# One loop of 48 rounds with a conditional body for the middle tiles of a mixture-of-experts stage, and 14 head rounds written out

## The chip, the cores and the metric

The kernel runs on one core of one Trainium2 chip. The metric is device time in microseconds (us), here the median of three runs of the kernel before: 1566.41 us (1562.13 to 1570.34). Engines are named as in the profile: PE is TensorE's matmul part, PEld its weight load, DVE is VectorE, ACT is ScalarE, POOL is GpSimd, SP is SyncE. Each engine has a sequencer of its own, which runs branches, register arithmetic and waits, and hands the rest to the engine.

## The reference, cut to what matters

One layer of a decoder is computed for 272 prompt positions (16 learned ones and 256 given) and 32 sample positions. First comes a mixer (a depthwise convolution branch and a gated delta rule branch), then a mixture of experts over the 288 tokens that are kept:

```
logits = xn @ w_router + b_router;  gates = softmax(top 4 of 32)
for each expert e, for the tokens that chose it:
    hmid = x @ w_up[e] + b_up[e]                 # 1024 -> 2048
    hg = min(hmid[:, :1024], 7);  hl = clip(hmid[:, 1024:], -7, 7)
    y += gate * ((hg * sigmoid(1.702 hg) * (hl + 1)) @ w_down[e] + b_down[e])
```

and a last RMSNorm. All is float32. An expert's weights are 8 MB for `w_up` and 4 MB for `w_down`; there are 32 experts.

## The kernel before

The first 550 us are the mixer and the router. Only the stage after it, with the experts, is touched.

**Tiles.** The tokens of an expert are cut into tiles of 32 (`SL`). Every expert has at least one tile; `nx` further tiles (at most `XB` = 35) are counted at run time. With these inputs `nx` is 19, so there are 51 tiles; which expert tile b belongs to comes from tables that DVE writes into `info_i` (lines 2318 to 2336): `info_i[b+1]` is the count that the arrival semaphores of this tile's expert must have reached.

**One step, `tile_step(b)`, on four engines.** PE: the bias (`up_bias`, L1273), the first four of eight chunks of `w_up` (`up`, L1287), the gathering of the next tile's tokens (L1255), a transpose (L1264), all eight chunks of `w_down` for the tile before (`down`, L1299), the last four chunks of `w_up` (L1287), and a second transpose (L1264). ACT copies and takes the sigmoid, and stores the finished tile (L1726, four DMAs). DVE clamps and multiplies (L2353 to L2362), takes the result of `down` (L2368) and compares positions for a coming tile. POOL adds up the choice matrices (L665 to L675). At the start of a step PE reads two counts from `info_i` (`landed_for`, line 1308).

**Weights.** SP loads them in one loop over the experts (lines 468 to 475): chunk k of `w_up` of the next expert goes out once PE has used chunk k in the last tile of this expert, then the eight chunks of `w_down` in the same manner. There is one buffer for each chunk, so the loads are never more than one expert ahead. SP's program waits in this order and the change leaves it alone.

**Order of the tiles.** Tiles 0 and 1 are written out. Tiles 2 to 15 (`HEAD` = 16) are one loop of 14 rounds on each engine. Then come 12 rounds (`MID`): each reads the number of its first tile from `info_i`, does it, and runs an inner loop of three rounds (`EXTRA`) in which a condition decides on one further tile. With `nx` = 19 the rounds 0 to 6 have three tiles and one skipped inner round, the rounds 7 to 11 two tiles and two skipped inner rounds: 31 tiles, and 17 skips. The last four tiles (47 to 50) are written out, with the combination of the results in between.

**Experts and tiles with these inputs**, read from the times at which SP issues: tiles {2,3}, {4}, {5}, {6,7}, {8,9}, {10,11}, {12,13,14}, {15,16}, {17,18}, {19,20}, {21}, {22,23}, {24}, {25,26}, {27}, {28}, {29,30}, {31,32}, {33}, {34,35}, {36,37}, {38,39}, {40}, {41,42}, {43}, {44}, {45,46}, {47,48}, {49}, {50}. First tiles of a middle round are 16, 19, 22, 25, 28, 31, 34, 37 (each but 16 after one skip; round 7 begins with 37), then 39, 41, 43, 45 (each after two skips); tile 47 follows two skips too.

Of the kernel before, what the change touches and what calls it, by code (L numbers as in the profile page):

```python
# [14 lines left out]
I32 = mybir.dt.int32  # L15
# [32 lines left out]
EXTRA = -(-XB // MID)  # L48
O_MID = 1 + NT + NE
# [65 lines left out]
def build(nc, a):  # L115
    ctx = ExitStack()
    with ctx:
# [51 lines left out]
        info_i = small(O_MID + MID, I32)  # L169
# [112 lines left out]
        info = temps[0:1, 2464:2464 + O_MID + MID]  # L282
        extra = temps[0:1, 2464 + O_MID + MID:2464 + O_MID + (1 + EXTRA) * MID].rearrange("p (i j) -> p i j", j=EXTRA)
# [203 lines left out]
        def _(pool):  # L487
# [173 lines left out]
            def selected(b):  # L661

                if not first(b):
                    pool.wait_ge(s["bias_used"], b)
                gt_(sel[0:NE * G], qsel[0:NE * G], selcol[0:NE * G, bass.ds(b, 1)].to_broadcast((NE * G, P)), ALU.mult  # L665
                    ).then_inc(s["sel_ready"], 1)

            def choose(b):

                pool.wait_ge(s["p_ready"], b)  # L670
                pool.wait_ge(s["match_ready"], b)
                gt_(psum2, peq[:, :, 0:2, :], peq[:, :, 2:4, :], ALU.add).then_inc(s["match_used"], 1)  # L672
# [33 lines left out]
            with pool.Fori(2, HEAD) as b:  # L706
# [3 lines left out]
            with pool.Fori(0, MID) as i:  # L710
                b = pool.value_load(info_i[0:1, bass.ds(i + O_MID, 1)], min_val=0, max_val=XB + MID) + HEAD
                choose(b)
                selected(b)
                with pool.Fori(0, EXTRA) as j:
                    with pool.If(i + j * MID < nx):
                        choose(b + j + 1)
                        selected(b + j + 1)
# [14 lines left out]
        def _(pe):  # L732
# [642 lines left out]
            with pe.Fori(2, HEAD) as b:  # L1375
                tile_step(b)
# [3 lines left out]
            with pe.Fori(0, MID) as i:  # L1380
                b = pe.value_load(info_i[0:1, bass.ds(i + O_MID, 1)], min_val=0, max_val=XB + MID) + HEAD
                tile_step(b)
                with pe.Fori(0, EXTRA) as j:
                    with pe.If(i + j * MID < nx):
                        tile_step(b + j + 1)
# [31 lines left out]
        def _(act):  # L1417
# [321 lines left out]
            with act.Fori(2, HEAD) as b:  # L1739
                tile_step(b)  # L1740
            nx = act.value_load(info_i[0:1, 0:1], min_val=0, max_val=XB)
            with act.Fori(0, MID) as i:
                b = act.value_load(info_i[0:1, bass.ds(i + O_MID, 1)], min_val=0, max_val=XB + MID) + HEAD
                tile_step(b)
                with act.Fori(0, EXTRA) as j:
                    with act.If(i + j * MID < nx):
                        tile_step(b + j + 1)
# [22 lines left out]
        def _(dve):  # L1770
# [607 lines left out]
            with dve.Fori(2, HEAD) as b:  # L2378
                tile_step(b)
# [3 lines left out]
            with dve.Fori(0, MID) as i:  # L2383
                b = dve.value_load(info_i[0:1, bass.ds(i + O_MID, 1)], min_val=0, max_val=XB + MID) + HEAD
                tile_step(b)
                with dve.Fori(0, EXTRA) as j:
                    with dve.If(i + j * MID < nx):
                        tile_step(b + j + 1)
# [79 lines left out]
```

## Time and profile before

| what | value |
|---|---|
| median of three runs | 1566.41 us (1562.13 to 1570.34) |
| the profiled execution: its own span | 1565.7 us (the median is 0.7 us above it) |
| PE busy | 1300.1 us, 83% |
| DVE, ACT, POOL busy | 530.9, 209.8, 225.4 us |
| mean granted clock of TensorE | 0.928 |
| DMA over the span | 480.52 MB, mean 307 GB/s |
| matmul records of a tile: L1287, L1299, L1255, L1273, L1264 | 64, 64, 24, 2, 4 (each with a weight load) |
| instruction queue q8 | 33 packets, 0.54 MB |

How to read it: the expert stage begins near 550 us. Its weights are 403 MB, which the DMA queues move at about 418 GB/s when they are never idle. So the first thing to look for is where they are idle, and what holds them there. Times of rows are microseconds from the start of the span.

### The profile page before, as it was taken

The numbers are of one execution on the slowest core, as the hardware profiler recorded it, in microseconds if no ns is written. First come the engines' busy times: TensorE is split into PE (matmuls) and PEld (weight loads), VectorE is DVE, ScalarE is ACT, GpSimd is POOL, SyncE is SP. The second block draws the span as 40 slices with busy tenths as digits, with TensorE's granted clock in tenths as the row PEclk, the third lists the DMA queues.
The fourth block names the chain that finished last, engine by engine and source line by source line (L and its number), as shares of the span: only waits on it lengthen the run. The fifth ranks groups of instructions, "written<-read, shape, count | busy, mean of one in ns | idle before, by whom it ended". The sixth has DMA issues, their size and how long they took to land.

```text
span 1565.7 us, 30929 instructions
## 1 busy us (share of the span) xinstructions
PE 1300.1 (83%) x11087; PEld 697.0 (45%) x11088; DVE 530.9 (34%) x1344; ACT 209.8 (13%) x561; POOL 225.4 (14%) x349
## 2 busy tenths in 40 slices
PE   7999999999898977669998996695796886857865
PEld 5778777778786532223443332231232332312322
DVE  2999756643573251111211111111111111111155
ACT  2111232414240210000000000000000000000001
POOL 2008700124220010000100000000010000001320
PEclk9999999999999998779999997898898998978987
DMA  7586455204037789999978999999999999999996
GB/s 186 125 267 158 101 128 143 86 9 109 1 119 230 279 364 419 420 410 416 419 290 357 405 417 418 419 419 416 419 419 417 406 390 412 418 417 419 418 372 237
DMA packets 147329, 480.52 MB, mean 307 GB/s; under 512 B 15438, under 2 KB 76118, under 8 KB 114471
## 3 DMA queue, kind: packets, MB, share of 16 engines
q1 hardware_dynamic: 135695, 463.37, 77.3%
q0 software_dynamic: 2560, 10.29, 1.6%
q10 hardware_dynamic: 9024, 6.17, 1.2%
q8 instruction: 33, 0.54, 0.1%
q14 instruction: 17, 0.14, 0.0%
HBM read 462.42 MB, written 18.21 MB: 307 GB/s over the span
## 4 chain that ended last, share of the span: by engine, by line
PE 59%; DMA 17%; DVE 8%; issue 6%; SPq 3%; POOL 3%; ACT 2%; DVEq 1%; POOLq 0%
PE bank L1287 17%; DMA arena<-in_w_up 16%; PE bank L1299 10%; PE bank L782 9%; PE bank L1255 5%; PE bank L1273 3%; DVE acc L1826 3%; PE bank L1174 2%; PE bank L1182 2%; PE bank L865 2%; POOL acc L548 2%; SPq L447 2%; SPq L450 1%; PE bank L1082 1%; POOL temps L545 1%
## 5 line engine op out<-in xcount | busy, mean ns | idle before, releaser
L1287 PE MATMUL bank<-arena,gate 128*32 128x512 f32 x3264 | 420.0, 643 | 125.4 <-DMA arena<-in_w_up 124.8
L1287 PEld LDWEIGHTS bank<-arena,gate 128*32 128x32 f32 x3264 | 103.9, 113 | 395.8 <-issue 270.7
L782 PE MATMUL bank<-arena 128*128 128x304 f32 (+1 forms) x1024 | 263.9, 420 | 3.7 <-DMA arena<-in_w_in 2.2
L2368 DVE COPY gate<-bank 128x256 f32<-128x256 f32 x46 | 19.6, 425 | 634.9 <-PE bank L1299 634.9
L782 PEld LDWEIGHTS bank<-arena 128*128 128x128 f32 x1024 | 196.9, 193 | 68.2 <-ACT zs L1497 3.1
L1299 PE MATMUL bank<-arena,gate 128*32 128x256 f32 x3264 | 190.5, 384 | 30.9 <-ACT gate L1717 29.3
L1299 PEld LDWEIGHTS bank<-arena,gate 128*32 128x32 f32 x3264 | 112.4, 111 | 96.7 <-issue 27.1
L1826 DVE SCALAR_TENSOR_TENSOR acc<-arena,pcol,acc x240 | 126.3, 609 | 0.1
L672 POOL TENSOR_TENSOR qkv<-qkv 128x192 f32<-128x192 f32 x46 | 29.4, 639 | 613.3 <-DVE qkv L2312 613.3
L1273 PE MATMUL bank<-qkv 128*128 128x512 f32 x102 | 59.5, 666 | 49.9 <-DVE gate L2354 23.4
L1255 PE MATMUL bank<-qkv 128*32 128x256 f32 (+1 forms) x1224 | 87.2, 401 | 2.0 <-POOL qkv L675 1.2
L1713 ACT ACTIVATE gate<-bank 128x256 f32<-128x256 f32 x51 | 19.6, 384 | 499.2 <-PE bank L1255 499.2
L1721 ACT ACTIVATE gate<-gate 128x256 f32<-128x256 f32 x51 | 21.3, 417 | 412.0 <-DVE gate L2353 412.0
L1255 PEld LDWEIGHTS bank<-qkv 128*32 128x32 f32 (+1 forms) x1224 | 35.7, 113 | 69.5 <-issue 59.1
L2353 DVE TENSOR_SCALAR gate<-bank 128x256 f32<-128x256 f32 x51 | 21.7, 425 | 113.8 <-PE bank L1287 113.8
L665 POOL TENSOR_TENSOR qkv<-qkv 128x128 f32<-128x128 f32 x51 | 20.4, 401 | 273.1 <-PE bank L1273 175.0
L1264 PEld LDWEIGHTS bank<-ident,gate 128*128 128x128 f32 x204 | 20.5, 141 | 63.3 <-issue 60.6
L1264 PE MATMUL bank<-ident,gate 128*128 128x128 f32 x204 | 44.9, 302 | 1.7 <-DVE gate L2362 1.2
L1273 PEld LDWEIGHTS bank<-qkv 128*128 128x128 f32 x102 | 15.6, 192 | 61.5 <-DVE gate L2354 30.7
L1826 DVE SCALAR_TENSOR_TENSOR qkv<-arena,pcol,qkv 128x272 f32 (+3 forms) x144 | 42.4, 372 | 0.0
L643 POOL TENSOR_TENSOR temps<-arena,lmask 128x1024 f32<-128x1024 f32 x12 | 28.4, 2364 | 47.6 <-PE bank L1082 36.7
L1174 PE MATMUL bank<-qkv,arena 128*128 128x288 f32 x128 | 32.7, 419 | 1.8 <-DVE qkv L2072 1.8
(424 smaller groups left out, 1169.7 us busy)
## 6 DMA issues: line engine op xcount, KB each, us to landing
arena<-in_w_up SPq DMA_DIRECT2D x256, 1024.0 KB, 12.7
arena<-in_w_down SPq DMA_DIRECT2D x256, 512.0 KB, 8.6
arena<-in_w_in SPq DMA_DIRECT2D x32, 1024.0 KB, 10.4
y_d<-gate ACTq DMA_DIRECT2D x188, 32.0 KB, 4.9
y_d<-gate POOLq DMA_DIRECT2D x1, 4608.0 KB, 28.3
arena<-in_w_conf_out SPq DMA_DIRECT2D x4, 1024.0 KB, 5.1
arena<-in_state_dn_S SPq DMA_DIRECT2D x8, 512.0 KB, 7.3
arena<-in_w_dn_out SPq DMA_DIRECT2D x1, 4096.0 KB, 15.2
```

What stands on the lines that cost most here:

```text
L447: sp.dma_start(wup[k], w_up_v[:, e, k, :]).then_inc(up_in[k], 16)
L548: nc.gpsimd.tensor_tensor(conf_samples, conf_samples, samp, ALU.add).then_inc(s["samp_chain"], 1)
L782: last = mm(bank[2 * (j % 2) + f][:, 0:cols.stop - cols.start], wring[:, slot, k, P * half:P * (half + 1)], rhs[:, k, cols], start=(k == 0 ...
L865: last = mm(bank[7][:, 0:N2], wring[:, j, k, P * f:P * (f + 1)], acc[:, k, TS], start=(k == 0), stop=(k == KC - 1))
L1174: last = mm(bank[m % 2][:, 0:N2], proj[:, k, P * m:P * (m + 1)], qkv[:, k, TS], start=(k == 0), stop=(k == KC - 1))
L1182: last = mm(bk[0:128, :], gate[:, k, h_cols(c)], wout[:, k, HALF * f:HALF * (f + 1)], start=(k == 0), stop=(k == KC - 1))
L1255: last = mm(bank[0][SL * q:SL * (q + 1), 0:W], pmat[0:HROWS[c], c, :], xn2[0:HROWS[c], c, W * q:W * (q + 1)], start=(c == 0), stop=(c == 2 ...
L1264: last = nc.tensor.transpose(dst[:, P * i:P * (i + 1)], src[:, P * i:P * (i + 1)], ident[:])
L1273: last = mm(bank[2][:], sel[0:NE * G], flat, start=True, stop=False, skip_group_check=True)
L1287: last = mm(hidden(q)[v], xgT[:, i, SL * q0:SL * (q0 + 1)], parts(wup[k], q)[v], start=False, stop=(k == KC - 1), skip_group_check=True)
L1299: last = mm(bank[6][SL * q:SL * (q + 1), 0:W], actT[:, i, SL * q0:SL * (q0 + 1)], wdn[k][:, W * q:W * (q + 1)], start=(k == 0), stop=(k == ...
L1826: last = stt(out, src(tap), weight(tap), out, ALU.mult, ALU.add)
```

## The change

The 14 rounds of the head loop become 14 written-out steps on PE, ACT, DVE and POOL, with the tile number as a constant. The 12 rounds with their inner loops become one loop of 48 rounds (`SLOTS`). Each round reads a number `nth` from `info_i`; zero means that the round does nothing, otherwise `nth + 15` is the tile. The order of tiles is the same, 31 rounds do a tile and 17 don't. DVE writes the table of 48 numbers in place of the one of 12, with a running sum.

```diff
-            with pe.Fori(2, HEAD) as b:
+            for b in range(2, HEAD):
                 tile_step(b)
             turn_gates()
             pe.wait_ge(s["mask_ready"], 3)
             nx = pe.value_load(info_i[0:1, 0:1], min_val=0, max_val=XB)
-            with pe.Fori(0, MID) as i:
-                b = pe.value_load(info_i[0:1, bass.ds(i + O_MID, 1)], min_val=0, max_val=XB + MID) + HEAD
-                tile_step(b)
-                with pe.Fori(0, EXTRA) as j:
-                    with pe.If(i + j * MID < nx):
-                        tile_step(b + j + 1)
+            with pe.Fori(0, SLOTS) as m:
+                nth = pe.value_load(info_i[0:1, bass.ds(m + O_MID, 1)], min_val=0, max_val=XB + MID)
+                with pe.If(nth > 0):
+                    b = nth + (HEAD - 1)
+                    tile_step(b)
```

The same on ACT, DVE and POOL (there with `choose(b)` and `selected(b)` in place of `tile_step(b)`). The table on DVE:

```diff
-            for j in range(EXTRA):
-                last = v.tensor_scalar(extra[:, :, j], iota_t[0:1, 0:MID], 0.0, None, ALU.mult)
+            for j in range(1 + EXTRA):
+                last = v.tensor_scalar(rank.rearrange("p (i j) -> p i j", i=MID)[:, :, j], iota_t[0:1, 0:MID],
+                                       info[:, 0:1], float(MID * (j - 1)), ALU.subtract, ALU.add)
             then(last)
-            for j in range(EXTRA):
-                last = v.tensor_scalar(extra[:, :, j], extra[:, :, j], info[:, 0:1], -float(MID * j), ALU.add, ALU.add)
-            then(last)
-            then(v.tensor_scalar(extra, extra, 0.0, None, ALU.max))
-            then(v.tensor_tensor(extra, extra, iota_t[0:1, 0:MID].unsqueeze(2).to_broadcast((1, MID, EXTRA)), ALU.min))
-            then(v.tensor_reduce(info[:, O_MID:O_MID + MID].unsqueeze(2), extra, AX.X, ALU.add))
-            then(v.tensor_tensor(info[:, O_MID:O_MID + MID], info[:, O_MID:O_MID + MID], iota_t[0:1, 0:MID], ALU.add))
-            v.tensor_copy(info_i[0:1, O_MID:O_MID + MID], info[:, O_MID:O_MID + MID])
+            then(v.tensor_scalar(rank, rank, 0.0, None, ALU.is_lt))
+            then(v.tensor_tensor_scan(runs, rank, ones[0:1, 0:SLOTS], -1.0, ALU.add, ALU.add))
+            then(v.tensor_tensor(runs, runs, iota_t[0:1, 0:SLOTS], ALU.subtract))
+            then(v.tensor_tensor(info[:, O_MID:O_MID + SLOTS], runs, rank, ALU.mult))
+            v.tensor_copy(info_i[0:1, O_MID:O_MID + SLOTS], info[:, O_MID:O_MID + SLOTS])
```

## Rows read from the trace of the kernel before

**Rows 1.** The page's part 4: the chain that ended last, by line.
```profile
PE bank L1287 17%; DMA arena<-in_w_up 16%; PE bank L1299 10%; PE bank L782 9%; PE bank L1255 5%; PE bank L1273 3%; DVE acc L1826 3%; PE bank L1174 2%; PE bank L1182 2%; PE bank L865 2%; POOL acc L548 2%; SPq L447 2%; SPq L450 1%; PE bank L1082 1%; POOL temps L545 1%
```

**Rows 2.** Windows, expert stage: stretch, length, busy by engine, clock, DMA share, GB/s.
```profile
562.00:803.00 241.00, 192.10 (x1990) 74.36 (x1982) 41.58 (x125) 14.41 (x39) 18.36 (x40) 0.90 1.02 417
803.00:853.00 50.00, 42.13 (x456) 17.85 (x459) 9.08 (x25) 3.22 (x9) 4.15 (x9) 0.97 0.69 271
853.00:1245.00 392.00, 307.64 (x3287) 112.92 (x3276) 59.92 (x166) 23.85 (x63) 28.67 (x62) 0.90 1.02 417
1245.00:1300.00 55.00, 48.19 (x500) 18.80 (x504) 9.76 (x27) 3.50 (x10) 4.55 (x10) 0.94 0.98 384
1300.00:1495.00 195.00, 143.39 (x1464) 52.70 (x1460) 29.45 (x82) 11.09 (x29) 28.80 (x47) 0.89 1.02 418
1495.00:1551.00 56.00, 40.67 (x408) 13.76 (x396) 29.20 (x51) 4.64 (x10) 5.30 (x5) 0.85 0.91 348
```

**Rows 3.** Timeline of PE, head: start, us, line, [idle before, and who ended it].
```profile
574.55 3.66 PE L1299 MATMUL bank<-arena,gate 128*32 128x256 f32 x64 [0.47 <-ACT gate L1717]
...
593.07 1.93 PE L1287 MATMUL bank<-arena,gate 128*32 128x512 f32 x8 [9.42 <-DMA arena<-in_w_up]
...
743.13 3.66 PE L1299 MATMUL bank<-arena,gate 128*32 128x256 f32 x64 [0.66 <-ACT gate L1717]
...
781.33 1.13 PE L1273 MATMUL bank<-qkv 128*128 128x512 f32 x2 [0.50 <-DVE gate L2354]
...
796.62 1.12 PE L1273 MATMUL bank<-qkv 128*128 128x512 f32 x2 [0.67 <-DVE gate L2354]
```

**Rows 4.** Landing time of the one `w_up` chunk issued at 780.6 (line 447).
```profile
DMA to landing us min/median/max: 13.8/13.8/13.8
```

**Rows 5.** Timeline of SP's queue: issues of weight loads.
```profile
814.06 12.47 SPq L447 DMA_DIRECT2D arena<-in_w_up  x8
...
850.65 13.05 SPq L447 DMA_DIRECT2D arena<-in_w_up  x8
...
1364.83 4.13 SPq L450 DMA_DIRECT2D arena<-in_w_down  x8
```

**Rows 6.** DMA queues 846 to 880: packets, MB, share of 16 engines.
```profile
q8 instruction: 3, 0.05, 0.5%
```

**Rows 7.** DMA queues 880 to 1440 (beside it only q10, the stores).
```profile
q1 hardware_dynamic: 41994, 228.57, 99.5%
```

**Rows 8.** PE's sequencer, lines 1381 and 1383: count, ns min/median/max, first and last start.
```profile
L1381 PEldq TENSOR_LOAD <-misc x12: 298/305/328, 844.3 to 1402.1; - x12
L1381 PEldq FUSED_REGOPS  x12: 151/162/173, 844.7 to 1402.5; - x12
L1381 PEldq SEQ_ASSERT  x12: 18/18/18, 844.9 to 1402.7; - x12
...
L1383 PEldq COMPARE_BRANCH  x33: 86/217/232, 875.3 to 1401.5; - x33
```

**Rows 9.** Timeline of PE, middle tiles.
```profile
846.73 2.07 PE L1273 MATMUL bank<-qkv 128*128 128x512 f32 x2 [4.85 <-issue]
...
870.40 3.66 PE L1299 MATMUL bank<-arena,gate 128*32 128x256 f32 x64 [0.47 <-ACT gate L1717]
...
893.68 1.12 PE L1273 MATMUL bank<-qkv 128*128 128x512 f32 x2 [0.88 <-DVE gate L2354]
...
1247.11 2.07 PE L1273 MATMUL bank<-qkv 128*128 128x512 f32 x2 [2.60 <-issue]
...
1281.33 1.12 PE L1273 MATMUL bank<-qkv 128*128 128x512 f32 x2 [1.91 <-DVE gate L2359]
...
1356.86 1.12 PE L1273 MATMUL bank<-qkv 128*128 128x512 f32 x2 [1.66 <-DVE gate L2359]
...
1448.46 1.12 PE L1273 MATMUL bank<-qkv 128*128 128x512 f32 x2 [0.77 <-DVE gate L2354]
```

**Rows 10.** Timeline of DVE, last tiles.
```profile
1483.48 0.42 DVE L2415 COPY gate<-bank 128x256 f32<-128x256 f32 x1 [17.62 <-remote]
```

More of the change, by code:

```diff
@@ L48 @@
 EXTRA = -(-XB // MID)
+SLOTS = MID * (1 + EXTRA)
 O_MID = 1 + NT + NE
@@ L168, in build @@
         iota_e = iota_t[:, 0:NE]
-        info_i = small(O_MID + MID, I32)
+        info_i = small(O_MID + SLOTS, I32)
         brt = small(32)
@@ L281, in build @@
         thr = temps[:, 2456:2457]
-        info = temps[0:1, 2464:2464 + O_MID + MID]
-        extra = temps[0:1, 2464 + O_MID + MID:2464 + O_MID + (1 + EXTRA) * MID].rearrange("p (i j) -> p i j", j=EXTRA)
+        info = temps[0:1, 2464:2464 + O_MID + SLOTS]
+        rank, runs = (temps[0:1, 2464 + O_MID + SLOTS * i:2464 + O_MID + SLOTS * (i + 1)] for i in (1, 2))
         tcmp = zs[:, :, :].rearrange("p k n -> p (k n)")[:, 0:(NT + 1) * NE].rearrange("p (t e) -> p t e", e=NE)
@@ L705, in _ @@
             selected(1)
-            with pool.Fori(2, HEAD) as b:
+            for b in range(2, HEAD):
                 choose(b)
@@ L709, in _ @@
             nx = pool.value_load(info_i[0:1, 0:1], min_val=0, max_val=XB)
[L710 to L717, printed above, removed]
+            with pool.Fori(0, SLOTS) as m:
+                nth = pool.value_load(info_i[0:1, bass.ds(m + O_MID, 1)], min_val=0, max_val=XB + MID)
+                with pool.If(nth > 0):
+                    b = nth + (HEAD - 1)
+                    choose(b)
+                    selected(b)
             for i in range(3):
@@ L1374, in _ @@
             tile_step(1)
-            with pe.Fori(2, HEAD) as b:
+            for b in range(2, HEAD):
                 tile_step(b)
@@ L1379, in _ @@
             nx = pe.value_load(info_i[0:1, 0:1], min_val=0, max_val=XB)
-            with pe.Fori(0, MID) as i:
-                b = pe.value_load(info_i[0:1, bass.ds(i + O_MID, 1)], min_val=0, max_val=XB + MID) + HEAD
-                tile_step(b)
-                with pe.Fori(0, EXTRA) as j:
-                    with pe.If(i + j * MID < nx):
-                        tile_step(b + j + 1)
+            with pe.Fori(0, SLOTS) as m:
+                nth = pe.value_load(info_i[0:1, bass.ds(m + O_MID, 1)], min_val=0, max_val=XB + MID)
+                with pe.If(nth > 0):
+                    b = nth + (HEAD - 1)
+                    tile_step(b)
             for i in range(LAST):
@@ L1738, in _ @@
             tile_step(1)
-            with act.Fori(2, HEAD) as b:
+            for b in range(2, HEAD):
                 tile_step(b)
             nx = act.value_load(info_i[0:1, 0:1], min_val=0, max_val=XB)
[L1742 to L1747, printed above, removed]
+            with act.Fori(0, SLOTS) as m:
+                nth = act.value_load(info_i[0:1, bass.ds(m + O_MID, 1)], min_val=0, max_val=XB + MID)
+                with act.If(nth > 0):
+                    b = nth + (HEAD - 1)
+                    tile_step(b)
             for i in range(LAST):
@@ L2377, in _ @@
             tile_step(1)
-            with dve.Fori(2, HEAD) as b:
+            for b in range(2, HEAD):
                 tile_step(b)
@@ L2382, in _ @@
             nx = dve.value_load(info_i[0:1, 0:1], min_val=0, max_val=XB)
[L2383 to L2388, printed above, removed]
+            with dve.Fori(0, SLOTS) as m:
+                nth = dve.value_load(info_i[0:1, bass.ds(m + O_MID, 1)], min_val=0, max_val=XB + MID)
+                with dve.If(nth > 0):
+                    b = nth + (HEAD - 1)
+                    tile_step(b)
             def add_tile(i, c, out):
```

## The prediction

> **What bounds the kernel now.** I read the chain of waits first [rows 1]. Its two largest lines are PE's `up` matmuls (17%) and the landing of `w_up` (16%), so the expert stage changes between the two, and an average says nothing of a gain. Next I read windows of that stage [rows 2]. The queues run at 417 or 418 GB/s with a share of 1.02 in three stretches: 562 to 803, 853 to 1245 and 1300 to 1495. There the loads set the time and PE waits. They fall below that in three others. Against 418 GB/s, 803 to 853 loses 50 x (1 - 271/418) = 17.6 us, 1245 to 1300 loses 55 x (1 - 384/418) = 4.5 us, and 1495 to 1551 loses 56 x (1 - 348/418) = 9.4 us. Only what PE does just before and in those three places moves the end. All else is given back at the next wait for a load, as the 9.42 us before 593.07 shows [rows 3].
>
> PE's own pace I read from its timeline. A head tile takes 796.62 - 781.33 = 15.29 us, a little over the usual 15.12 because its start was late by 0.17 (idle 0.67 in place of 0.50) [rows 3]. Two tiles of an expert so take about as long as its 12.6 MB at 417 GB/s, 30.2 us. With two tiles to an expert the margin is thin, and a three-tile expert, {12,13,14}, empties the queue.
>
> **Part 1: the head written out.** Tile 1 is written out already. Its wait ahead of `down` costs 0.47 us of idle, that of a tile in the head loop 0.66 [rows 3]: the tile number is a constant, and no sum is made between the arrival and the first matmul. So 0.19 us goes for each head tile. Fourteen tiles would give 2.7 us, but not all can be kept. The last `w_up` chunk for tile 12 was issued at 780.6 and landed 13.8 us later, at 794.4 [rows 4]. PE uses it at 794.7 or so (tile 13 starts at 796.62, less two transposes and the 1 us of the chunk), which leaves PE 0.3 us there. Whatever tiles 2 to 12 save beyond 0.3 is spent waiting for this chunk. What stays: 0.3, the late start of tile 13 (0.17, as the branch and its arithmetic go), and 0.19 each at tiles 13, 14 and 15, in all 1.0 us, of which some 0.8 lies ahead of the issue at 814.06 that ends the first gap [rows 5]. At the change to the middle PE idles 4.85 us [rows 9] and its next load issue is that of 850.65. This stall is made of a wait for DVE's copy and then of reading `nx`, the tile number and two counts, one after the other. The new loop reads the same and adds a branch and a sum, by the lengths of rows 8 about 0.2. So 0.8 to 1.0 less 0.2 to 0.3 would be kept; as the 0.3 of slack at that chunk is read to a tenth or two at best, I book a saving of 0.5 us for part 1. Bounds: 0 to 2.9 (all fourteen, and the late start).
>
> **Part 2: code to be fetched.** Between 846 and 880 three instruction packets were fetched, 0.05 MB and 0.5% of 16 x 34 us, so 2.7 us of one DMA engine's time, 0.9 each [rows 6]. That window is the first round of the middle loop, which has two bodies: at most 24 KB of code for PE in a body. After it, from 880 to 1440, there is no instruction packet at all [rows 7], so both bodies stay on chip for all the rounds. Thirteen more bodies are up to 312 KB, or 19 packets, 17 us of one DMA engine. If they are spread over the 16 engines that is 1.1 us of loading; an engine that gets one more than its share holds a chunk's landing back by 0.9. Up to tile 12 about three quarters of it fall. I take 0.8 us late at the chunk of 794.4; bounds 0 and 17 (all on one engine, which then is the slowest part of every chunk).
>
> The Trainium skill ("Runtime: NRT & Kernel Launch", Instruction fetch mechanics) says that a taken branch to a page outside a two-page window forces a fetch before execution goes on, and that kernels therefore prefer full unrolling. By that rule each of the 14 back edges of the head costs a fetch, at least the 0.9 of a packet: 12.6 us to be gained. The row without any q8 packet in 560 us of looping [rows 7] speaks against it here.
>
> **Part 3: DVE's table.** It replaces 11 tiny operations with 9, a few tenths of a microsecond less, ahead of tile 1. The wait of 9.42 us for a load at 593.07 hides either sign [rows 3]. If that cover were gone, it would be worth under 0.5. Price: 0.
>
> **Part 4: the middle loop.** PE's sequencer must read the tile number in every round now. One read is a load of 0.305, arithmetic of 0.162 and an assertion of 0.018 [rows 8], with some 0.06 between instructions (below), 0.67 us. The old skip had two branches (0.217 each for a taken one) and two pieces of arithmetic; two skips against one cost 1.91 - 0.88 = 1.03 or 1.66 - 0.88 = 0.78 of visible idle [rows 9], so a skip is about 0.8, which also gives the 0.06. A new skip is 0.8 + 0.67 = 1.5, and each tile's own round is longer by 0.67.
>
> The sequencer runs ahead of the matmuls, so part is hidden. A tile after no skip shows the 0.50 of DVE's clamping and has slack. A first tile of a round after one skip does about 1.5 us more sequencer work than that and shows 0.88, 0.38 beyond, so the slack is 1.1. The added 0.67 fits in it and leaves 0.45. Hence after the change: no skip 0.50 (as now), one skip 0.5 + 1.5 - 0.45 = 1.5 (now 0.88), two skips 3.0 (now 1.91 or 1.66). Where the sequencer was held to the last chunk's landing it has no lead: the 2.60 before 1247.11 becomes 3.2 [rows 9]. In addition the second and third tiles of a round now add up their number ahead of `down`, as first ones do: 0.66 in place of 0.47 [rows 3, 9].
>
> What decides: queued behind the late PE are SP's loads. From 853 to 1245 an expert's first chunk is issued well ahead of the time at which its queue would run dry, and the worst added delay, 1 to 2 us for {19,20} and {29,30}, fits. So 0 there. Three places don't:
> - 1245 to 1300, where every delay empties the queue. Tile 37 starts 0.6 later, tile 38 adds 0.19, tile 39 (two skips, 1281.33) adds 1.2. Sum 2.0.
> - Tile 43 (1356.86): tile 42 adds about 1.0 after a held sequencer (0.67, part of which was slack, and 0.19 at `down`), tile 43 1.3. The `w_down` issue at 1364.83 [rows 5] is then 2.3 late; the eight loads ahead of it last until about 1369, and a load needs some 4 us to land. That hides 1.8 and leaves 0.5.
> - The tail. From the last wait for a load (tile 45) on, PE sets the pace: tile 46 adds 0.19, tile 47 (two skips and the exit, idle 0.77 now [rows 9]) 1.1. The 17.62 us before DVE's copy at 1483.48 [rows 10] belong to POOL's fetches, which start after the store of tile 46, so they move along rather than absorb it. Sum 1.3.
>
> The other engines run the same rounds. ACT, DVE and POOL each have some 4 to 10 us free between the end of a step and the next arrival, against 3 us for two skips and a round. Price 0; if ACT's cover were gone, 1 us for each of the five tiles after two skips.
>
> **Part 5: the clock.** After 4.85 us idle the first matmuls took 2.07 in place of 1.12: the granted clock fell to the lower level (1.2 GHz), and so did it after 2.60. After 1.91 and 1.66 it had not [rows 9]. Idles of 3.0 us now come before tiles 39 and 43. A fall costs 0.95 us at L1273 by these rows. The first chunks after it are slow too; I put them at 0.65, an estimate, so 1.6. I take half of one as reaching the end, 0.8; bounds 0 and 3.2.
>
> **Sum.** -0.5 + 0.8 + 0 + 2.0 + 0.5 + 1.3 + 0.8 = +4.9 us. On the profiled span, 1565.7, that is 1570.6. The median of the runs lies 0.7 above that span, so 1571.3, in round numbers 1571.
>
> **Rivals.**
> - *Faster, by the head.* All that the head saves is kept (2.9), because the chunk of 794.4 isn't what PE ran against, and the skips are hidden by a sequencer that runs further ahead. Price -2.9 and, at most, the 1 us of part 3 and of a shorter change: about 1563. For it: 0.66 against 0.47. Against it: 1.66 and 1.91 show that skips aren't hidden now. It decides once the middle adds less than 2.9. Chance 0.15.
> - *Fetches at branches (the rule named in part 2).* 12.6 us gained and 4.9 lost, 1559. Chance 0.03.
> - *The skips cost more.* The clock falls before tiles 39, 43 and 47 and stays down through the four chunks of `up` that follow. These take twice the 1.0 us of a chunk for as long as it stays down, up to 1.8 us more. Three falls at 0.95 + 1.8, 8.2, instead of the 0.8: +7.4, which gives 1578.7. For it: the fall after 2.60. Chance 0.2.
> - *Fetches on one DMA engine.* Three quarters of 17 us instead of 0.8: 1583. Against it: little, as no row names the engine of a packet; but the stretch 562 to 803, the first rounds of the head loop in it, ran at the same 417 as the one without fetches [rows 2, 7]. Chance 0.05.
> - The forecast's own case has 0.57.
>
> **Numbers.** What a measurement can tell from no change is about 0.5%, 7.8 us, so 1558.6 to 1574.2. The forecast's case lies inside with nine parts of ten, as does the head's; the third and the fourth rival are slower. That gives faster 0.03, same 0.74, slower 0.23. The range goes from the head's rival to the dearer skips: 1562 to 1579.
>
> **What would show it.** The wait before L1299 in the head 0.47; load issues at 814 and 850.6 within 1 us of now; about 50 packets on q8 in place of 33, all but a few before 850; the idle before tile 39 near 3.0 and the stretch 1245 to 1300 at less than 384 GB/s; 853 to 1245 as long as now. It is wrong if the first gap after 803 moves by more than 2 us, if loads slow down in the head, or if tile 39's idle stays under 2.

## The result, and the profile after

The changed kernel takes 1575.48 us (median of 20 runs, 1571.22 to 1579.41), the kernel before 1566.41 (20 runs, 1561.01 to 1575.78). The ratio is 1.0054 with an interval of 1.004 to 1.0068: 9 us slower, where 4.9 were forecast. It lies inside the range of 1562 to 1579, and just beyond the 7.8 us (0.5%) that the prediction named as its bound of "no change", to which it had given 0.74.

From the page of the changed kernel: its span, the busy time of each engine, the instruction queue and the chain by line. The lines of the code have moved by one: L1272 is the bias, L1286 `up`, L1298 `down`, L448 and L451 are SP's loads.

```profile
span 1576.4 us, 30926 instructions
...
PE 1310.9 (83%) x11087; PEld 701.4 (44%) x11088; DVE 530.8 (34%) x1342; ACT 209.7 (13%) x561; POOL 225.3 (14%) x349
...
q8 instruction: 49, 0.80, 0.2%
```

PE does the same number of matmuls in 10.8 us more busy time (1300.1 before): part of that is the same work at a lower clock, as the rows below show (the mean granted clock was 0.918, 0.928 before). The 16 packets more on q8 are the 13 bodies written out. The spans differ by 10.7 us. About 2 of these can't be put down to the change: the last `w_up` chunk of {2,3}, before which only one head tile has run differently, landed at 610.3 before and at 612.3 after. In the twelve profiles used here this landing lies between 610.0 and 611.7 where PE's head is a loop, and anywhere from 608.8 (e2) to 613.0 (e4) where it is written out. So times are compared below from there on.

Windows of the expert stage of the changed kernel, same stretches and columns as [rows 2]:

```profile
562.00:803.00 241.00, 190.01 (x1968) 65.56 (x1968) 42.53 (x125) 14.46 (x38) 18.35 (x40) 0.89 1.02 416
803.00:853.00 50.00, 42.33 (x469) 16.24 (x465) 9.07 (x25) 3.42 (x9) 4.15 (x9) 0.97 0.73 285
853.00:1245.00 392.00, 311.00 (x3282) 123.54 (x3278) 58.26 (x161) 23.48 (x62) 27.69 (x60) 0.89 1.01 413
1245.00:1300.00 55.00, 46.84 (x498) 18.74 (x494) 9.60 (x27) 3.42 (x9) 4.74 (x10) 0.94 0.98 382
1300.00:1495.00 195.00, 145.99 (x1444) 55.11 (x1436) 25.50 (x70) 11.06 (x29) 26.88 (x44) 0.87 1.00 407
1495.00:1551.00 56.00, 41.88 (x366) 13.71 (x362) 29.02 (x50) 2.77 (x7) 8.02 (x10) 0.76 0.93 362
```

The windows stand still while the work moves later, so the second one holds less of the gap and the third a piece of it (413 in place of 417). The new loss is in the fifth: 407 GB/s where it was 418. 195 x (1 - 407/418) is 5.1 us of loading that a full queue would have done; before there was none. Cut finer, 3.0 us of it fall between 1370 and 1380 (292 GB/s), at tile 43, where the forecast had put only 0.5. From 1300 to 1320 it is 1.4, mostly the gap of the fourth window that has moved across its end, and from 1460 to 1480 it is 1.3.

Timeline of PE of the changed kernel; the first two are of the head, then tiles 16, 19, 37, 39, 43 and 47 [rows 3, 9]:

```profile
775.72 3.66 PE L1298 MATMUL bank<-arena,gate 128*32 128x256 f32 x64 [0.47 <-ACT gate L1715]
783.78 1.10 PE L1272 MATMUL bank<-qkv 128*128 128x512 f32 x2 [0.60 <-DVE gate L2349]
...
849.27 2.07 PE L1272 MATMUL bank<-qkv 128*128 128x512 f32 x2 [5.05 <-issue]
...
897.00 1.12 PE L1272 MATMUL bank<-qkv 128*128 128x512 f32 x2 [1.31 <-DVE gate L2354]
...
1250.88 1.12 PE L1272 MATMUL bank<-qkv 128*128 128x512 f32 x2 [2.41 <-issue]
...
1285.51 1.60 PE L1272 MATMUL bank<-qkv 128*128 128x512 f32 x2 [3.26 <-issue]
...
1364.42 2.00 PE L1272 MATMUL bank<-qkv 128*128 128x512 f32 x2 [2.75 <-issue]
...
1458.33 1.12 PE L1272 MATMUL bank<-qkv 128*128 128x512 f32 x2 [1.67 <-DVE gate L2354]
```

Most idles are close to those forecast: 1.31 after one skip (1.5 forecast, 0.88 before), 3.26 and 2.75 after two (3.0 forecast, 1.91 and 1.66 before), 1.67 at tile 47 (0.77 before). One is not: before tile 37, 3.2 were forecast and the row has 2.41, less than the 2.60 of before. Where it says `issue`, PE had its data and its sequencer was still reading and branching. The durations behind them tell of the clock: 1.60 and 2.00 in place of 1.12. Every middle tile has the same instructions between L1272 and its first matmul of `down`. Where none of them waits for a load, this distance is 7.15 us at the higher level of the clock (2.4 GHz) and about 8.8 when the clock falls to the lower (1.2 GHz) at its start. Tiles 39 and 43 took 7.15 before and take 8.79 now. The granted clock (the third number from the right, 1.00 is 2.4 GHz) behind the start of tile 43, changed kernel and then kernel before:

```profile
1365.00:1367.00 2.00, 2.00 (x6) 0.20 (x8) 0.00 (x0) 0.00 (x0) 0.39 (x1) 0.50 1.02 421
```

```profile
1358.00:1360.00 2.00, 2.00 (x20) 0.58 (x24) 0.00 (x0) 0.00 (x0) 0.40 (x1) 1.00 1.01 416
```

The chain that ended last, changed kernel, around tile 43 (start, us, what):

```profile
1362.37 0.42 DVE gate L2354
1362.80 1.63 issue
1364.42 2.00 PE bank L1272 x2
1366.42 4.33 PE bank L1286 x32
...
1373.21 3.66 PE bank L1298 x64
```

Here the chain runs through PE. SP's timeline of the changed kernel, the same issues as [rows 5]:

```profile
816.73 12.26 SPq L448 DMA_DIRECT2D arena<-in_w_up  x8
...
853.15 12.46 SPq L448 DMA_DIRECT2D arena<-in_w_up  x8
...
1374.04 5.21 SPq L451 DMA_DIRECT2D arena<-in_w_down  x8
```

The first two are 2.7 and 2.5 us later than in [rows 5], the third 9.2.

**Where the time went.** The landing of an expert's last `w_up` chunk is a mark by which the stage can be cut up. The table has distances between such landings, in us, from one profile of each kernel. Its last three columns are the distance from L1272 to `down` at tiles 37, 39 and 43, 7.15 where the clock did not fall. The kernels named e1 to e10 are those of the experiments below. Stretch A runs from {6,7} to {12,13,14}, B from {36,37} to {40}, C from {41,42} to {44}, D from {45,46} to {50}; "13-16" is from the start of tile 13 to that of tile 16.

```
kernel                    A    13-16    B     C      D    tile 37  39    43
before                   92.3   50.1   65.1  61.1  109.8   9.93   7.15  7.15
after                    93.5   49.8   66.9  64.1  112.2   8.79   8.79  8.79
e1_head_loop             92.1   50.2   66.1  63.9  111.0   8.85   8.83  8.79
e2_head_out              93.5   49.7   65.9  61.6  107.9   8.79   8.85  8.85
e3_run_bound             93.5   48.9   61.4  61.1  109.8   7.15   7.15  7.16
e4_slots36               93.6   49.9   62.0  61.8  111.7   7.15   8.79  7.15
e5_bound_loop            92.1   49.3   61.4  61.1  107.1   7.15   7.15  7.15
e6_warm_skips            93.5   49.8   67.6  64.5  111.2   8.79   8.79  8.85
e7_pe_old_nest           93.6   49.7   64.5  61.1  107.8   8.85   7.15  7.15
e8_head_out_not_pe       92.1   50.1   64.4  61.1  108.7   7.15   8.84  7.15
e9_warm_wide             93.5   50.5   64.9  63.2  112.7   7.18   7.15  7.15
e10_late_wait            92.0   45.3   61.4  61.1  106.9   7.16   7.15  7.19
```

From the landing of {2,3} to that of {50}, after against before, beside what the forecast had booked there:

```
stretch                     forecast   measured
{2,3} to {12,13,14}           +0.3       +0.9     (parts 1 and 2)
{12,13,14} to {36,37}          0         +0.4
B                             +2.0       +1.8
{40} to {41,42}                0         +0.3
C                             +0.5       +3.0
{44} to {45,46}                0          0
D                             +1.3       +2.4
clock, booked apart           +0.8        -       (within B and C)
sum                           +4.9       +8.8
```

The medians differ by 9.1, so little is outside of these stretches. D differs by up to 2 us between kernels with the same code in it (107.8 to 109.8 with the old middle loop), so of its 2.4 no more than the sign and the rough size can be trusted; A, B and C repeat far better.

### The profile page after: what moved, and what is told of

Its sections match the earlier page's. It is cut to its first block, busy times and chain, and to the rows that moved or that the text cites. A ratio compares the mean times of both kernels' runs of the same rounds, so it can differ in the third digit from the quotient of the medians.

```text
span 1576.4 us, 30926 instructions
## 1 busy us (share of the span) xinstructions
PE 1310.9 (83%) x11087; PEld 701.4 (44%) x11088; DVE 530.8 (34%) x1342; ACT 209.7 (13%) x561; POOL 225.3 (14%) x349
## 4 chain that ended last, share of the span: by engine, by line
PE 65%; DMA 20%; DVE 5%; SPq 4%; issue 4%; ACT 2%; POOL 0%; DVEq 0%; POOLq 0%
PE bank L1286 18%; DMA arena<-in_w_up 16%; PE bank L781 14%; PE bank L1298 10%; PE bank L1254 5%; DMA arena<-in_w_in 3%; PE bank L1272 3%; PE bank L1173 2%; PE bank L1181 2%; PE bank L864 2%; SPq L451 1%; PE bank L1081 1%; PE bank L1092 1%; ACT gate L1715 1%; SPq L448 1%
## 5 line engine op out<-in xcount | busy, mean ns | idle before, releaser
L1286 PE MATMUL bank<-arena,gate 128*32 128x512 f32 x3264 | 429.8, 657 | 115.8 <-DMA arena<-in_w_up 115.3
L1286 PEld LDWEIGHTS bank<-arena,gate 128*32 128x32 f32 x3264 | 106.7, 115 | 393.6 <-issue 278.7
L1298 PE MATMUL bank<-arena,gate 128*32 128x256 f32 x3264 | 189.0, 383 | 31.2 <-ACT gate L1715 30.3
L1298 PEld LDWEIGHTS bank<-arena,gate 128*32 128x32 f32 x3264 | 114.1, 110 | 93.8 <-issue 30.3
L1272 PE MATMUL bank<-qkv 128*128 128x512 f32 x102 | 61.1, 683 | 56.1 <-issue 21.9
L1272 PEld LDWEIGHTS bank<-qkv 128*128 128x128 f32 x102 | 15.7, 194 | 67.3 <-issue 36.9
```

What stands on the lines that cost most here:

```text
L1272: last = mm(bank[2][:], sel[0:NE * G], flat, start=True, stop=False, skip_group_check=True)
L1286: last = mm(hidden(q)[v], xgT[:, i, SL * q0:SL * (q0 + 1)], parts(wup[k], q)[v], start=False, stop=(k == KC - 1), skip_group_check=True)
L1298: last = mm(bank[6][SL * q:SL * (q + 1), 0:W], actT[:, i, SL * q0:SL * (q0 + 1)], wdn[k][:, W * q:W * (q + 1)], start=(k == 0), stop=(k == ...
```

## The experiments

My theory: nearly all of the loss is in the middle loop on PE, whose sequencer reads the table once for each of 48 rounds; the written-out head costs a little by its code fetches. The rival: the head's code makes the difference; a third: other engines than PE.

**The middle alone.** The head loop kept on all engines, the 48 rounds as in the change.

```diff
-            for b in range(2, HEAD):
+            with pe.Fori(2, HEAD) as b:       # and on ACT, DVE, POOL
                 tile_step(b)
```

> The change with its head loop kept: only the loop of 48 rounds is new. Theory (the loss is in the middle loop: a table read in every round, dearer skips, and the clock that falls in their idle): nearly all of the loss stays, 1572 to 1576 us against 1566.4 before, and the last up chunk of the experts in the head lands as early as before. Rival (the written-out head costs as much, by its instruction fetches): 1567 to 1570 us.

Measured: 1575.16 us, ratio 1.0062 (1.0048 to 1.0076). The middle alone loses all that the change loses, by the medians. B and C are longer than before by 1.0 and 2.8 us, and the clock falls at tiles 39 and 43 as in the changed kernel.

**The head alone.** The kernel before, with its 14 head rounds written out.

```diff
-            with pe.Fori(2, HEAD) as b:       # and on ACT, DVE, POOL
+            for b in range(2, HEAD):
                 tile_step(b)
```

> The kernel before with only the head's 14 rounds written out. Theory: 1565 to 1568 us, with about 16 more packets on the instruction queue, 1 to 1.5 us of lateness at the loads of the head, part of it given back by 0.19 us a tile. Rival (the fetches are the loss): 1571 us or more.

Measured: 1567.92 us, ratio 1.002 (1.0006 to 1.0033), 1.8 us slower. The two effects, 9.1 and 1.8, add up to 10.9 where the change has 9.1; the intervals are about 2 us to each side, so that agrees. The DMA queues of this kernel from 615 to 830 (columns: packets, MB, share of 16 engines):

```profile
q8 instruction: 16, 0.26, 0.5%
```

Sixteen packets, of the page's 50, take 0.5% of 16 x 215 us, 17 us of one DMA engine, while the queues are full. The next experiment says whose they are.

**Which engine's head.** The kernel before, with the head written out on ACT, DVE and POOL, and looped on PE.

```diff
 # kernel before; ACT, DVE and POOL:
-            with act.Fori(2, HEAD) as b:
+            for b in range(2, HEAD):
                 tile_step(b)
 # PE keeps:  with pe.Fori(2, HEAD) as b
```

> The kernel before with the head written out on ACT, DVE and POOL, and PE's head kept as a loop. Theory (the cost of the written-out head is the fetching of PE's code): 33 packets on the first instruction queue, the last up chunk of expert {12,13,14} lands 184 us after that of {2,3} as before, and 1565 to 1567 us. Rival (the other engines' code or timing is it): that distance 1 us longer, and 1567 to 1569 us, as with all four written out.

Measured: 1568.77 us, ratio 1.0008 (0.999 to 1.0026): no difference that can be told. The median lies above the 1565 to 1567 that I had expected and inside the range of the rival, so the time doesn't decide; the distance and the packets do. From the landing of {2,3} to that of {12,13,14} it is 183.6 us (184.1 before, 185.2 in e2). The page's line for the instruction queue of this kernel:

```profile
q8 instruction: 33, 0.54, 0.1%
```

There are 33 packets as before, and none at all from 615 to 830. So the 16 are PE's. (A second instruction queue, q14, has 3 small packets more than before, 20 in place of 17, 0.02 MB: the code of the other engines.) Their price is stretch A: 93.5 or 93.6 us in all seven kernels whose PE has the head written out, 92.0 to 92.3 in all five in which it is a loop. That is 1.2 to 1.6 us.

**Only PE's middle undone.** The changed kernel, with the old two loops back on PE only, and both tables.

```diff
-            with pe.Fori(0, SLOTS) as m:
-                nth = pe.value_load(info_i[0:1, bass.ds(m + O_MID, 1)], min_val=0, max_val=XB + MID)
-                with pe.If(nth > 0):
-                    b = nth + (HEAD - 1)
-                    tile_step(b)
+            with pe.Fori(0, MID) as i:
+                b = pe.value_load(info_i[0:1, bass.ds(i + (O_MID + SLOTS), 1)], min_val=0, max_val=XB + MID) + HEAD
+                tile_step(b)
+                with pe.Fori(0, EXTRA) as j:
+                    with pe.If(i + j * MID < nx):
+                        tile_step(b + j + 1)
```

> The change, but PE alone runs its middle tiles in the old nest of 12 rounds with an inner loop, from the old table, which DVE writes beside the new one. The other three engines run the 48 rounds. Theory (the loss of the middle is PE's sequencer, the others have time to spare): as the kernel before with the head written out, 1566 to 1569 us. Rival (ACT, DVE or POOL is late after two skips): 1572 us or more.

Measured: 1568.89 us, ratio 1.0018 (1.0001 to 1.0034), the value of the head alone. The window from 1245 to 1300 and, in PE's timeline, tiles 39 and 43 of this kernel (its L1275 is the bias):

```profile
1245.00:1300.00 55.00, 47.64 (x506) 18.60 (x502) 10.56 (x29) 3.83 (x10) 5.27 (x12) 0.97 1.01 401
```

```profile
1283.25 1.12 PE L1275 MATMUL bank<-qkv 128*128 128x512 f32 x2 [1.72 <-DVE gate L2369]
...
1359.43 1.12 PE L1275 MATMUL bank<-qkv 128*128 128x512 f32 x2 [1.66 <-DVE gate L2369]
```

ACT, DVE and POOL run the 48 rounds here, and the idles of PE, C and the time are those of the old loop. Price 0 for the three other engines holds; the middle's loss is PE's sequencer.

**Fewer skips.** 36 rounds in place of 48, so 5 skips in place of 17, and never two in a row. The table then has room for `nx` up to 24 only, not 35; the inputs have 19.

```diff
-EXTRA = -(-XB // MID)
+EXTRA = 2
```

> The change with 36 rounds in place of 48 (two extra tiles a round of twelve at most, enough for these inputs): 12 of the 17 skipped rounds go, the table read in every round stays. Theory (skips are what costs): tiles 39, 41, 43, 45 and 47 come after one skip, the others after none; no fall of the clock there, 1563 to 1568 us. Rival (the read in every round costs by itself): 1573 us or more.

Measured: 1568.98 us, ratio 1.0027 (1.0013 to 1.004): 6.5 us less than the change by the medians, 4.2 by the ratios, and just above what was expected. Its interval overlaps that of e2 (1.0006 to 1.0033), which has the same head and the old middle: reading the table in each round costs little by itself, and the loss is in the rounds that read and do nothing. Tiles 39, 42 and 43 of this kernel:

```profile
1281.62 1.83 PE L1272 MATMUL bank<-qkv 128*128 128x512 f32 x2 [2.41 <-issue]
...
1343.29 2.05 PE L1272 MATMUL bank<-qkv 128*128 128x512 f32 x2 [1.62 <-DVE gate L2354]
...
1360.84 1.12 PE L1272 MATMUL bank<-qkv 128*128 128x512 f32 x2 [1.30 <-DVE gate L2354]
```

One skip gives 1.30 (the 1.31 of the changed kernel's tile 19), and C comes down from 64.1 to 61.8. Before tile 39 one skip gave 2.41 this time, as it has a load to wait for just before and the sequencer was held to it, and the clock fell once more. It fell at tile 42 too, after only 1.62 (8.79 to `down`), against the "no fall" that I had expected.

**No skips.** One loop to a bound known at run time: nothing to read and nothing to skip. First with the head written out, then with the head loop.

```diff
-            with pe.Fori(0, SLOTS) as m:
-                nth = pe.value_load(info_i[0:1, bass.ds(m + O_MID, 1)], min_val=0, max_val=XB + MID)
-                with pe.If(nth > 0):
-                    b = nth + (HEAD - 1)
-                    tile_step(b)
+            with pe.Fori(HEAD, nx + (NE - LAST)) as b:    # and on ACT, DVE, POOL
+                tile_step(b)
```

> The change, but the middle loop runs over exactly the tiles there are: its bound is the count read at run time, its variable is the tile, and there is no table read, no condition and no skipped round. Theory: every middle tile starts like one after no skip (idle 0.5 us before L1272), no fall of the clock before tiles 39 and 43, so 1558 to 1563 us, under both kernels. Rival (the head's fetches are the loss, the middle was hidden): 1568 us or more.

> The loop with a bound read at run time as in the third experiment, and the head's 14 rounds kept as a loop, so that nothing more is fetched than before. Theory (the middle gains some 4 us without skips, the head's fetches cost 1 to 2): 1561 to 1564 us against 1566.1, and 33 packets or fewer on the instruction queue. Rival (the written-out head is neutral, and what the third experiment gained in the middle is lost for another reason): as the third, 1565 to 1567 us.

Measured: 1565.63 us, ratio 0.9996 (0.9985 to 1.0008), for the first, above the 1558 to 1563 that I had expected; 1564.1 us, ratio 0.9978 (0.9962 to 0.9994), for the second, at the upper end of the 1561 to 1564 expected. The window 1245 to 1300 of e3_run_bound:

```profile
1245.00:1300.00 55.00, 50.47 (x570) 21.24 (x574) 9.68 (x27) 4.14 (x12) 4.55 (x10) 1.00 1.02 419
```

The queue is full and the clock does not fall: B is 61.4, at the pace of the loads. Against the change 9.9 us are gone, 5.5 in B, 3.0 in C, 2.4 in D and 0.9 between tiles 13 and 16, by the profiles. Over the kernel before the gain is small. By the profiles B gives 3.7 and tiles 13 to 16 give 1.2, A takes 1.2 back for the written-out head, and C gives nothing, as the old loop had that skip hidden: 3.7 in all. The medians show only 0.8 of it, and where the rest goes stays open. The head loop is the better form here too, by 1.5 us of the medians or 2.8 by the ratios.

**The clock by itself.** PE is given small matmuls whose results nobody uses, in every skipped round, to keep its clock up. First three of 128x128, then one of 128x512.

```diff
                 with pe.If(nth > 0):
                     b = nth + (HEAD - 1)
                     tile_step(b)
+                with pe.If(nth < 1):
+                    for _ in range(3):
+                        mm(bank[1][:, 0:P], ones[:], strict[:], start=True, stop=True)
```

```diff
+                with pe.If(nth < 1):
+                    mm(bank[1][:, 0:4 * P], ones[:], lmask[:, 0:4, :].rearrange("p a n -> p (a n)"), start=True, stop=True)
```

> The change, and in each skipped round PE does three 128x128 matmuls into a bank that this loop doesn't use, so that the array isn't idle while its sequencer goes through the skips. Nothing of the result depends on them. Theory (the clock falls in the idle of two skips and costs 1.6 us at each of tiles 39 and 43): from L1272 to the first matmul of down these tiles take 7.2 us in place of 8.8, the idle itself is no shorter, and the time falls by 2 to 4 us, to 1571 to 1574. Rival (the idle alone is the loss): within 1 us of the change, 1575 to 1577.

> The change, and in each skipped round PE does one 128x512 matmul (1.1 us of PE by the rows of L1272) into a bank that this loop doesn't use; three 128x128 ones hadn't kept the clock up. Theory (a fall of the clock costs 1.6 us at tile 39 and at tile 43, on top of the idle): tiles 39 and 43 take 7.2 us from L1272 to the first matmul of down in place of 8.8, the idle stays 3.2 to 3.9 us longer than a transpose away, and the stretch from the last up chunk of {41,42} to that of {44} shrinks from 64.1 to 62.5 or so; 1572 to 1575 us. Rival (the clock is not what costs, or does not follow from this idle): 8.8 again, 64 and 1575 to 1578.

Measured: 1578.17 us, ratio 1.0065 (1.0042 to 1.0088), for the small ones. I had expected 1571 to 1574. The clock fell as before, at tiles 37, 39 and 43, so this run says nothing on its price. For the wide one: 1576.98 us, ratio 1.0063 (1.0041 to 1.0085). Here the clock was kept at these three tiles (it fell once elsewhere, at tile 23, after 1.97 us of idle), as PE's timeline of e9_warm_wide shows (L1385 is the added matmul):

```profile
1282.93 1.88 PE L1385 MATMUL bank<-lmask,ones 128*128 128x512 f32 x4
1286.44 1.12 PE L1272 MATMUL bank<-qkv 128*128 128x512 f32 x2 [1.63 <-issue]
...
1362.01 1.88 PE L1385 MATMUL bank<-lmask,ones 128*128 128x512 f32 x4
...
1365.64 1.12 PE L1272 MATMUL bank<-qkv 128*128 128x512 f32 x2 [1.75 <-issue]
```

L1272 takes 1.12 at both, and the distance to `down` is 7.15 at both. B and C are 2.0 and 0.9 us shorter than in the changed kernel, although each skip now has a second branch and a matmul. The total is not lower, against what I had expected (1572 to 1575). Other stretches are longer: {22,23} to {36,37} by 1.8, where most skips had been hidden and the longer ones seem not to be, and tiles 13 to 16 by 0.7, where there is no skip and the cause stays open. The fall's price at a tile, 1.64 us, is shown; that it is worth having back in the total is not.

**The wait before the middle.** The 4.07 us before tile 16 in e5_bound_loop are left. PE waits there for a copy by DVE (`mask_ready`) which only the last four tiles need, and then reads `nx`. In this kernel `nx` is read before tile 1 and the wait stands behind the middle loop; the rest is e5_bound_loop.

```diff
+            nx = pe.value_load(info_i[0:1, 0:1], min_val=0, max_val=XB)
             tile_step(1)
             with pe.Fori(2, HEAD) as b:
                 tile_step(b)
             turn_gates()
-            pe.wait_ge(s["mask_ready"], 3)
-            nx = pe.value_load(info_i[0:1, 0:1], min_val=0, max_val=XB)
             with pe.Fori(HEAD, nx + (NE - LAST)) as b:
                 tile_step(b)
+            pe.wait_ge(s["mask_ready"], 3)
```

> The loop with a bound read at run time and the head's loop kept (the fastest so far), and on PE two things moved: the count is read before tile 1, and the wait for DVE's copy of the gates stands behind the middle loop, ahead of the last four tiles, which are the first to use it. Theory (the 4.9 us of idle before tile 16 are that wait and the reads behind it, and the first load after tile 16 waits for them with the queue empty): idle before tile 16 under 2.5 us, no fall of the clock there, the load issue after it 3 to 4 us earlier, 1559 to 1562 us. Rival (the wait hides nothing that the loads see, or it turns up before the last four tiles): as the fifth experiment, 1563 to 1565 us.

Measured: 1557.14 us (1555.44 to 1559.88), ratio 0.9939 (0.9918 to 0.9959), faster than both kernels, and below the 1559 to 1562 that I had expected. Tile 16 in e5_bound_loop, and then in e10_late_wait:

```profile
845.43 1.69 PE L1269 MATMUL bank<-qkv 128*128 128x512 f32 x2 [4.07 <-issue]
```

```profile
842.71 1.13 PE L1269 MATMUL bank<-qkv 128*128 128x512 f32 x2
```

and the second and the fourth window of e10_late_wait, where the queue had gaps [rows 2]:

```profile
803.00:853.00 50.00, 46.25 (x547) 20.76 (x543) 9.07 (x25) 4.14 (x11) 4.15 (x9) 1.00 0.78 302
...
1245.00:1300.00 55.00, 50.85 (x601) 22.31 (x596) 9.77 (x27) 4.14 (x11) 4.73 (x10) 1.00 1.02 419
```

The idle is gone and with it the fall of the clock behind it: from tile 13 to 16 takes 45.3 us, three times the 15.1 of a tile, where it took 49.3. The run moved two things, the wait and the read of `nx`, and doesn't say how much each is worth. By the medians this kernel is 7.0 us faster than e5_bound_loop, by the profiles 3 from the landing of {2,3} to that of {50}. A part of the difference is the executions profiled: that of e5 was the fastest of its twelve (1560.08, 4 below their median), that of e10 was 2 above its median. Where the gain lies beyond the 4 us before tile 16 stays open. The stretch keeps the queue busier (302 GB/s, 271 before), and 1245 to 1300 is at the full 419.

## Why the prediction was right, and where it was short

**In the middle loop the mechanism was right.** Sign, engine and places came as forecast. PE's sequencer pays for the rounds that read and do nothing; the added idle is 0.43 after one skip (0.6 forecast), 1.1 and 1.35 after two (as worked out from [rows 8, 9]), and 0.9 at tile 47 (1.1 forecast). Experiment e7 shows that no other engine has a part in it. From 853 to 1245 next to nothing is lost ({12,13,14} to {36,37} is 449.0 us in place of 448.6). The loss is at the three places named: B, C and D. In D, PE starts tile 48 35.6 us after the last landing for {45,46}, where it was 34.1: 1.5, near the forecast's 1.3. The other 0.9 of D lies behind that, in code that is the same.

**B came out right in part by luck.** It is +1.8, with 2.0 forecast. The term held that tile 37 starts 0.6 later and that tiles 38 and 39 add 1.4; measured from the landing of the chunk before, tile 37 starts 4.5 us behind it in place of 4.1, so 0.5, and the distance from tile 38 to tile 39 is 17.9 in place of 16.3, so 1.5. But the clock gave 1.1 back at tile 37 and took 1.6 at tile 39, which makes 2.5, and 0.7 of that was hidden before the next landing. None of these three was in the term.

**Tile 43 was mis-sized, and is the largest piece of the miss.** The term said 2.3 late, 1.8 hidden, 0.5 left. C measures 3.0. From the last landing for {41,42} to the issue of `w_down` it is now 1374.04 - 1343.9 = 30.1 us, before it was 1364.83 - 1338.5 = 26.3: 3.8 late. Of that 1.1 is the idle (2.75 - 1.66) and 1.1 what tile 42 adds; these 2.2 are the forecast's 2.3. The other 1.6 is the fall of the clock, which lengthens the way from L1272 to `down`, and which the term had left to part 5. That is the larger part of the 2.5 missing. The rest is cover: 3.8 late with 3.0 lost is 0.8 hidden, not 1.8, and in e1_head_loop it is 1.1. The cover came from two rounded times, "about 1369" and "some 4 us to land", whose difference was taken for exact. In e4_slots36, where the fall is at tile 42, the same issue comes 2.3 late, the forecast's own figure, and 0.7 is lost, near the forecast's 0.5.

**The clock was booked once for the whole kernel.** The forecast took half of one fall, 0.8, with 3.2 (two falls) as its bound. Idles of 3.0 were forecast for tiles 39 and 43, and the trace of before had shown a fall after 2.60 [rows 9]; by its own rows the sum should have held a fall at both, 1.6 each, less what is hidden. It happened at both. The estimate of 1.6 for one was right (1.64). Tile 37 went the other way: the 9.93 of before became 8.79. Its granted clock fell at 1246.0 before, in the idle ahead of L1273, and now falls at 1251.9, a microsecond after L1272 has begun.

This also explains why copies of one code differ. In the old middle loop tile 39 kept the clock before (idle 1.91) and in e7 (1.72), and lost it in e2 (2.08) and e8 (1.97); tile 37 lost it after 2.60 before and in e7, and kept it after 2.63 in e8. B came out anywhere between 64.4 and 65.9. The idle alone does not decide it: before tile 43 it is 1.66 in the kernel before, in e7 and in e2, and the clock fell there in e2 only. With the idles of the change at tiles 39 and 43, 2.7 to 3.3, it fell at both in both profiles of its middle loop without added matmuls (after and e1).

The Trainium skill ("TensorE: Matmul & The Clock Gate", Part 1) says that the clock rate follows how busy the array has lately been, by a window that runs free, so that the same kernel differs between runs. The trace agrees as far as it goes: 7.15 and 8.8 both occur for one code at one place. A forecast for a kernel that sits there needs both outcomes priced at each place, not half of one.

**The head.** Its saving was there, but smaller. L1298's idle fell to 0.47 as forecast, but that of L1272 in a head tile rose from 0.50 to 0.60, so a tile takes 15.00 in place of 15.12: 0.12, not 0.19. The fetches cost more than 0.8: stretch A is 1.2 to 1.6 us longer. Together parts 1 and 2 came to +0.9 up to {12,13,14} and -0.3 from tile 13 to tile 16, by the profiles, and the head alone costs 1.8 us by its median (0.9 to 5.2 by the interval of its ratio), where the forecast had +0.3. The number of packets was right (50 forecast, 49).

The sign that the issues at 814 and 850.6 would stay within 1 us failed: they came 2.7 and 2.5 later. By the prediction's own words a shift of more than 2 us at that gap makes it wrong there. Of the 2.7, 2.0 were there when the chunks of {2,3} had landed, and that differs from profile to profile; 0.9 are the head's. The bound was drawn tighter than one profile of this kernel repeats. Another of its signs of being wrong, loads that slow down in the head, came in small: 1.2 us in A, where the forecast had itself booked 0.8.

**Rivals.** *Faster, by the head* fell: the head alone is not faster, and the middle adds three times the 2.9 from which it would have decided. *Fetches at branches* fell: a branch back in the head or middle loop costs no fetch. Between 846 and 1440, in most of the 48 rounds, the changed kernel has one packet:

```profile
q8 instruction: 1, 0.02, 0.0%
```

The Trainium skill ("Runtime: NRT & Kernel Launch", Instruction fetch mechanics) would prefer the code written out. On this kernel the loop is the better form, in both pairs that differ in it (before and e2 by 1.8 us, e5 and e3 by 1.5): the code that is looped stays, and the one written out is loaded over queues that are full. *Fetches on one DMA engine* fell: 17 us of fetching delayed the loads by 1.2 to 1.6, near the 1.1 that an even spread would give and far from 17. *The skips cost more* was half true. Two of its three falls happened, at 1.64 each and not at 2.75; the third, at tile 47, did not, as its idle is only 1.67. The measured 1575.5 lies between the forecast (1571.3) and this rival (1578.7), a little nearer to the rival, and my chance of 0.2 for it was too small, given the row with the fall after 2.60.

**The chances.** 0.74 for "same" doesn't follow from the prediction's own shares. Nine tenths of 0.57 and of 0.15 are 0.65. The two rivals called slower have 0.25 together, and a tenth of the forecast's case makes 0.31, where it gave 0.23. Beside that, it rested on a sum of 4.9 whose largest unknowns (a second fall, less cover at tile 43, dearer fetches) all pointed to slower. With both falls in it the sum is 7.3, close under the 7.8 of its bound.

## What to carry to other kernels

A round that does nothing isn't free when the engine that sets the pace must read memory to find that out: here 1.44 us of its sequencer for each (PE's sequencer before tile 37, from branch to branch), seen most where two come in a row. Loop to a bound read once, read it early, and put a wait where its data is first used (here 4 us of idle and a fall of the clock). When added idle time comes near a length after which the trace shows the clock falling (here as short as 1.6 us), price the fall at each such place, and both outcomes; and write a loop out only if the queue that must bring the code has room.

## What the runs showed of the hardware

- A loop on PE with two bodies, at most 24 KB of code each by [rows 6], ran for 560 us with no packet on the instruction queue [rows 7]. Sixteen fetches of 16 KB among full load queues delayed the loads by 1.2 to 1.6 us in all.
- The fall of TensorE's clock from 2.4 to 1.2 GHz added 1.64 us to the 7.15 from L1272 to `down`. It came after idles as short as 1.60 us (tile 30 of e1_head_loop, where L1272 took 2.07) and as long as 5.05, and stayed out after 2.63 (tile 37 of e8_head_out_not_pe). Three matmuls of 128x128 in each skip did not prevent it at tiles 37, 39 and 43; one of 128x512 in float32 (1.88 us for the two before a tile) did.
- A sequencer's read of a number from SBUF is dear for its engine: the load of 0.305 us with its arithmetic comes to 0.67 [rows 8], and PE's idle after two skips rose by 0.9 to 1.35 us at tiles 39, 43 and 47, so most of two reads shows. At tiles 41 and 45, which follow a wait for a load, it rose by 0.5.
